# A decoder layer on one core: three re-orderings of VectorE's work in the feed-forward

## The chip, the core and the metric

The kernel runs on one core of a Trainium2 chip. A core has a matrix engine (TensorE, PE in the profile; its weight loads are PEld), three engines for element-wise work (VectorE or DVE, ScalarE or ACT, GpSimd or POOL) and a sync engine (SP) that starts transfers (DMA). Each engine works through its own list of instructions in order and waits for the others through semaphores. The metric is the device time of one execution in microseconds (us), lower is better; a kernel's time is the median of several executions.

## The reference, cut to what matters

The program is one layer of a decoder over 1024 tokens with 1024 features in float32. After attention and an output projection, the part that the change touches is the feed-forward, a squared ReLU between two matrices of 1024 x 4096 and 4096 x 1024:

```python
h = h + merged @ w_out[i]
n2 = _rmsnorm(h, g_mlp[i])     # h / sqrt(mean(h*h) + EPS) * g
h = h + jnp.square(jax.nn.relu(n2 @ w_ff1[i])) @ w_ff2[i]
```

## The kernel before

**Layout and precision.** Activations lie transposed, 128 features on the partitions and 1024 tokens along the row; `first` and `second` are the two halves of the tokens. A float32 product is made of three fast ones: every operand x is split into a rounded high part `x_hi` (a ScalarE copy) and a low part `x_lo = x - x_hi` (a subtraction on VectorE or GpSimd), and TensorE adds hi·hi, hi·lo and lo·hi in PSUM. So each operand needs a high part and then a low part before TensorE may use it.

**Seven products.** Both feed-forward matrices are multiplied as two-by-two blocks with seven products, P1 to P7, instead of eight. This needs sums of blocks. On the input's side there are seven blocks for each of four pairs of features q = 0 to 3: B11, B21, B22 straight from the input, and T1 to T4, which are sums (`t12` holds T1 and T2, `t34` holds T3 and T4). On the weights' side are the sums `s_raw`, on the output's side the sums `u_one` (P1, then P1 + P6 + P7, read out on the way), `u_two` and `c11`, `c12`, `c21`, `c22`.

**The output projection and the input blocks** (lines 2021 to 2048 on VectorE). When the projection has left pair q in PSUM, VectorE copies it to `hp` (this is h), ScalarE scales it to `n_pair` and rounds it to `b_hi`. VectorE makes four sums into `t12` and `t34`, of which the third needs the first and the fourth the third; then the four low parts `b_lo`, in the order B11, B21 with B22, T1 with T2, T3 with T4. `pair_sums(q)` adds the squares of h for the norm. For the last pair `pair_sums` stands after the low parts. ScalarE's order for the last pair is: the copies to `n_pair`, `b_hi` of B11 and of B21 with B22, the high parts of two weight sums, `b_hi` of `t12` (waits for the third sum) and of `t34` (for the fourth), the squares (`take_squares`), and then the loop over products.

**The first matrix** is done in 16 units of 256 output columns. The products of all units stand in one list, `PRODUCTS`, which begins

```python
PRODUCTS = [(0, "P1"), (0, "P2"), (1, "P1"), (1, "P2"), (0, "P6"), (0, "P5"), (0, "P7"), (1, "P6"), (0, "P4"),
            (0, "P3"), (1, "P5"), (1, "P7"), (2, "P1"), (2, "P2"), (1, "P4"), (1, "P3")]
```

and goes on in the same way. A product is 12 matmuls, three for each pair q. TensorE runs the first four products over pairs 0 to 2, then their last three matmuls each for pair 3, then all others whole. P6, P7 and P4 add onto a PSUM bank that ScalarE has to copy first (`copy_chain`, into `u_one` or `u_two`); P3 waits for `add_c22` of its unit, since that reads the bank. After product 5 TensorE sums the squares over the partitions (`square_sums`), ScalarE takes the square root of each half of the tokens into `rms` (one table load, then two instructions that raise `root_done` to 1 and 2), and VectorE inverts it (`inverse`).

The norm's scale is applied only behind the product: `relu` on VectorE computes max(c, 0) · rms, ScalarE squares (`hid_square`), VectorE makes the sums for the second matrix (`block_sums`), and SP stores the unit. `add_c11(u + 1)` waits until the store of unit u - 1 has landed, since it overwrites the same tile. VectorE's order around the norm, in the code below from `add_c11(0)` on, was written by hand.

**The second matrix** (`SECONDS`, 112 products of 12 matmuls, `second_product`) reads the stored units back. A refill k brings one block into the place that the first matrix has left: SP loads it, ScalarE rounds it (`hid_high`), VectorE takes the low part (`hid_low(0, k)`, two instructions). The refills 0 to 6 are B11, B21, T2, T1, T3, T4, B22; so refill 3 (T1) is for P5 and refill 4 (T3) for P7. The list begins (0, P1), (0, P2), (0, P6), (0, P5), (0, P7), (1, P1), (0, P4), (1, P2), (0, P3), (1, P6), (1, P5). After each product VectorE adds its two PSUM banks to h (`add_product`), and P6, P7, P4 and the later P5, P3 and P2 wait for such an add, because they go on with, or take over, a bank.

Of the kernel before, what the change touches and what calls it, by code (L numbers as in the profile page):

```python
# [27 lines left out]
ALU = mybir.AluOpType  # L28
# [70 lines left out]
def build(nc, x, p, positions, g_mix, w_in, g_cq, w_uq, g_ckv, w_ukv, w_pa, w_pb, w_out, g_mlp, w_ff1, w_ff2,  # L99
          g_ple, w_ple_gate, w_ple, g_final, out):  # L100
    _, S, D = x.shape
# [16 lines left out]
    OUT_N = D // (2 * WCOL)  # L118
# [17 lines left out]
    with ctx:  # L136
# [3 lines left out]
        def at(name, off, shape, dt=F32):  # L140
            return nc.alloc_sbuf_tensor_at(name, [P] + shape, dt, offset=base + off)
# [49 lines left out]
        hp, n_pair = at("hp", R1, [2, S]), at("n_pair", R1 + 8 * K, [2, S])  # L191
        t12, t34 = at("t12", R1 - 4 * K, [S]), at("t34", R2 - 4 * K, [S])
# [46 lines left out]
        rms = at("rms", MISC, [S])  # L239
# [46 lines left out]
        def tile_ps(half, j, n=1):  # L286
            return bank(4 * half + 2 * j, 2 * n)

        def sem(name):
            return ctx.enter_context(nc.semaphore(name))  # L290
# [88 lines left out]
        t_ready = sem("t_ready")  # L379
# [97 lines left out]
        B11, B21, B22, T1, T2, T3, T4 = range(7)  # L477
# [1203 lines left out]
        def _(dve):  # L1681
# [3 lines left out]
            def link(ins):  # L1685

                steps[0] += 1
                ins.then_inc(dve_step, 1)
                dve.wait_ge(dve_step, steps[0])

            def group(slabs=0, turn=False):
                half, done, _, free = at_.group(slabs, turn)
                complete(dve, done)
                return half
# [303 lines left out]
                at_.end(DT // 2)  # L1998

            dve.memset(sq_sum[:, :], 0.0).then_inc(sq_ready, 1)  # L2000
            def inverse(n):
                dve.wait_ge(root_done, n)
                link(dve.reciprocal(rms[:, :], rms[:, :]))

            N2_ORDER = [1, 3, 0, 2, 5, 7, 4, 6]

# [6 lines left out]
            def pair_sums(q):  # L2013
                dve.wait_ge(h_sq, q + 1)
                dve.tensor_tensor(gated[:, 0, :], gated[:, 0, :], gated[:, 1, :], ALU.add).then_inc(sq_pair, 1)
                dve.wait_ge(sq_pair, q + 1)
                dve.wait_ge(sq_ready, q + 1)
                dve.tensor_tensor(sq_sum[:, :], sq_sum[:, :], gated[:, 0, :], ALU.add).then_inc(sq_ready, 1)

            first, second = slice(0, HALF), slice(HALF, S)  # L2020
            for q in range(2 * OUT_N):
                half = group(2)
                if q:
                    dve.wait_ge(h_spilled, 16 * q)
                for c in (1, 0):
                    if c == 0:
                        dve.wait_ge(n_done, 2 * q + 1)
                    dve.tensor_copy(hp[:, c, :], tile_ps(half, c)).then_inc(h_copied, 1)
                dve.wait_ge(h_copied, 2 * (q + 1))
                dve.wait_ge(n_done, 2 * (q + 1))  # L2030
                dve.sem_inc(psum_free[half], 1)
                dve.tensor_tensor(t12[:, first], n_pair[:, 0, second], n_pair[:, 0, first], ALU.subtract).then_inc(t_ready, 1)
                dve.tensor_tensor(t34[:, first], n_pair[:, 1, second], n_pair[:, 0, second], ALU.subtract).then_inc(t_ready, 1)
                dve.wait_ge(t_ready, 4 * q + 1)
                dve.tensor_tensor(t12[:, second], n_pair[:, 1, second], t12[:, first], ALU.subtract).then_inc(t_ready, 1)
                dve.wait_ge(t_ready, 4 * q + 3)
                dve.tensor_tensor(t34[:, second], n_pair[:, 1, first], t12[:, second], ALU.subtract).then_inc(t_ready, 1)
                if q < 2 * OUT_N - 1:
                    pair_sums(q)
                for j, (src, at0, n) in enumerate(((n_pair[:, 0, first], B11, 1), (n_pair[:, 1, :], B21, 2),  # L2040
                                                   (t12[:, :], T1, 2), (t34[:, :], T3, 2))):
                    dve.wait_ge(b_hi_done, 4 * q + j + 1)
                    if j >= 2:
                        dve.wait_ge(t_ready, 4 * q + 4)
                    dve.tensor_tensor(b_lo[q][:, at0:at0 + n, :].rearrange("q a n -> q (a n)"), src,
                                      b_hi[q][:, at0:at0 + n, :].rearrange("q a n -> q (a n)").bitcast(F32),
                                      ALU.subtract).then_inc(b_lo_done, 1)
            pair_sums(2 * OUT_N - 1)

            def sums_of_blocks(u):  # L2050
# [22 lines left out]
            def add_c11(u):  # L2073
                if u == 1:
                    dve.wait_ge(h_spilled, 16 * 2 * OUT_N)
                if u >= 2:
                    dve.wait_ge(hid_stored[u % 2], 48 * (u // 2))
                dve.wait_ge(a_used, POS[u, "P2"] + 1)
                wait_chain(u, "P1")
                dve.tensor_tensor(c_out[u % 2][0][:, first], u_one[:, :], unit_bank(u, 1), ALU.add).then_inc(c11_done, 1)  # L2080
# [9 lines left out]
            def relu(u, c, part, done, src=None):  # L2090
                if src is None:
                    dve.wait_ge(done, u + 1)
                dst = c_out[u % 2][c][:, part]
                dve.scalar_tensor_tensor(dst, dst if src is None else src, 0.0, rms[:, part], ALU.max,
                                         ALU.mult).then_inc(relu_done, 1)
# [21 lines left out]
            def hid_low(i, k):  # L2117
                b = REFILL[k][0]
                for j in range(2):
                    r = 2 * (i % 2) + j  # L2120
                    dve.wait_ge(hid_hi_done, 14 * i + 2 * k + j + 1)
                    dve.tensor_tensor(b_lo[r][:, b, :], b_lo[r][:, b, :].bitcast(F32), b_hi[r][:, b, :].bitcast(F32),  # L2122
                                      ALU.subtract).then_inc(hid_lo_done, 1)

            add_c11(0)
            sums_of_blocks(1)
            add_c11(1)
            inverse(2)
            add_c22(0)
            relu(0, 0, first, c11_done)  # L2130
            relu(1, 0, first, c11_done)
            relu(0, 1, second, c22_done)
            last_sum(1)
            take_c21(0)
# [20 lines left out]
                if u + 2 < UNITS_1:  # L2155
                    sums_of_blocks(u + 2)

            hid_low(0, 3)
            latest = {}

            def add_product(o, ab):
# [23 lines left out]
            for o, (w, name) in enumerate(SECONDS):  # L2185
                add_product(o, 0)
                add_product(o, 1)
                if o == 0:
                    hid_low(0, 4)
                if o in (2, 4):  # L2190
                    hid_low(0, 4 + o // 2)
                if o in LATE_AT:
                    late_sum(LATE_AT.index(o))
                if o - 1 in HIGH_AT:
                    hid_low(*HIGH_AT[o - 1])
                if POS_2[PAIRS_2 - 1, "P6"] <= o < LAST_2 - 1:
                    h_low(o - POS_2[PAIRS_2 - 1, "P6"])
# [638 lines left out]
```

## Time and profile before

| | |
|---|---|
| median of 3 runs | 1603.19 us (1602.77 to 1603.57) |
| the profiled execution, its own time | 1601.97 us |
| its span, first to last instruction | 1600.20 us |
| TensorE busy | 1564.4 us, 98% of the span |
| VectorE, ScalarE, GpSimd busy | 1174.3, 680.0, 645.2 us |
| the chain that ended last, by engine | TensorE 91%, VectorE 6%, others 3% |
| matmuls of the first matrix (line 2704) | 849.3 to 1161.3 us, 1344 |
| matmuls of the second matrix (line 2745) | 1161.6 to 1469.0 us, 1344 |
| mean granted clock of TensorE | 0.997 of 2.4 GHz |

TensorE's busy share says little by itself, since matmuls overlap in its pipeline; what counts is where it waits. The chain that ended last is followed back from the last instruction, at each step to what released it. In a timeline row the bracket is the idle time of the engine just ahead of the instruction and what the profile takes to have ended it; a wait for several things is put down to the one that came last by the profile, which can be the wrong one. PE, DVE, ACT and POOL name the engines, L2704 is line 2704 of the kernel, and a row may hold several like instructions (x3).

### The profile page before, as it was taken

The page shows a single profiled execution, that of the slowest core. Times are in us where ns is not written, and L with a number is a line of the kernel's source. Part 1 is how long each engine was busy: PE and PEld are TensorE (multiplying, and loading weights), DVE is VectorE, ACT ScalarE, POOL GpSimd, SP SyncE. Part 2 cuts the span into 40 slices and gives each one's busy share as a digit, 9 for nine tenths or more (in the row PEclk, how much of TensorE's full clock was granted, in tenths as well). Part 3 has the DMA queues.
Part 4 walks back from the last instruction along what each step waited for, and adds up shares of the span by engine and source line. Part 5 has one row for each costly group of instructions (what it writes and reads, how often), then busy time and mean ns, then how long its engine had stood idle before and what let it go on. Part 6 is the DMA issues. An engine that isn't in the chain of part 4 may idle for free.

```text
span 1600.2 us, 22709 instructions
## 1 busy us (share of the span) xinstructions
PE 1564.4 (98%) x8512; PEld 1282.0 (80%) x8512; DVE 1174.3 (73%) x1695; ACT 680.0 (42%) x1127; POOL 645.2 (40%) x401
## 2 busy tenths in 40 slices
PE   7999999999999999999999999999999999999997
PEld 5778888788788878788887888888778888888786
DVE  7679999991766676544347777777799999998444
ACT  5432432322576668511335343343444444445223
POOL 2222542122210112022116445444789898885230
PEclk9999999999999999999999999999999999999999
DMA  5311222324400001124442454445595444421112
GB/s 169 96 40 54 93 91 92 92 90 112 118 2 2 28 15 54 54 85 165 131 140 71 145 172 145 150 158 164 210 336 187 145 145 172 161 102 40 47 59 106
DMA packets 115241, 177.47 MB, mean 111 GB/s; under 512 B 19105, under 2 KB 73377, under 8 KB 115009
## 3 DMA queue, kind: packets, MB, share of 16 engines
q1 hardware_dynamic: 111296, 162.44, 31.0%
q10 hardware_dynamic: 3680, 13.63, 2.4%
q8 instruction: 65, 1.06, 0.3%
q14 instruction: 40, 0.32, 0.1%
q0 software_dynamic: 160, 0.02, 0.0%
HBM read 123.24 MB, written 49.68 MB: 108 GB/s over the span
## 4 chain that ended last, share of the span: by engine, by line
PE 91%; DVE 6%; ACT 1%; DMA 1%; issue 1%; POOL 0%; SPq 0%; ACTq 0%; DVEq 0%
PE ps L2299 36%; PE ps L2745 18%; PE ps L2704 16%; PE ps L2574 4%; PE ps L2589 4%; PE ps L2536 2%; PE ps L2558 2%; PE ps L2444 2%; PE ps L2348 1%; PE ps L2383 1%; PE ps L2540 1%; PE ps L2405 1%; PE ps L2506 1%; DMA x_tok<-in_x_dram 1%; DVE b_lo L2122 1%
## 5 line engine op out<-in xcount | busy, mean ns | idle before, releaser
L1058 POOL TENSOR_TENSOR w_lo<-w_raw,w_hi 128x1024 fp32r<-128x1024 f32 x67 | 165.8, 2476 | 486.2 <-ACT w_hi L1213 465.8
L1132 POOL TENSOR_TENSOR a_lo<-s_raw,a_hi 128x512 fp32r<-128x512 f32 x128 | 189.6, 1489 | 95.8 <-ACT a_hi L1497 95.2
L1213 ACT ACTIVATE w_hi<-w_raw 128x1024 fp32r<-128x1024 f32 x67 | 70.9, 1059 | 345.6 <-PE ps L2299 282.5
L2704 PE MATMUL ps<-b_hi,a_hi 128*128 128x512 f32 x448 | 175.3, 391 | 4.2 <-POOL a_lo L1132 1.8
L2745 PE MATMUL ps<-b_hi,a_hi 128*128 128x512 f32 x448 | 174.4, 389 | 2.4 <-DVE h L2172 2.4
L1132 POOL TENSOR_TENSOR a_lo<-f_raw,a_hi 128x512 fp32r<-128x512 f32 x96 | 136.1, 1433 | 96.5 <-ACT a_hi L1497 96.5
L2704 PE MATMUL ps<-b_hi,a_lo 128*128 128x512 f32 x448 | 174.4, 389 | 0.0
L2745 PE MATMUL ps<-b_hi,a_lo 128*128 128x512 f32 x448 | 174.3, 389 | 0.0
L2704 PE MATMUL ps<-b_lo,a_hi 128*128 128x512 f32 x448 | 174.3, 389 | 0.0
L2745 PE MATMUL ps<-b_lo,a_hi 128*128 128x512 f32 x448 | 174.3, 389 | 0.0
L2299 PE MATMUL ps<-n_hi,w_hi 128*128 128x512 f32 x544 | 168.2, 391 | 2.4 <-ACT rel L1273 1.2
L1799 DVE TENSOR_SCALAR_CACHE_REDUCE tested<-sc,bar_i 128x384 bf16<-128x384 f32 (+2 forms) x192 | 169.0, 943 | 1.7 <-POOL sc L1074 0.6
L2299 PE MATMUL ps<-n_hi,w_lo 128*128 128x512 f32 x544 | 167.6, 389 | 0.0
L2299 PE MATMUL ps<-n_lo,w_hi 128*128 128x512 f32 x544 | 167.5, 389 | 0.0
L2172 DVE TENSOR_TENSOR h<-h,ps 128x512 f32<-128x512 f32 x224 | 142.8, 677 | 22.6 <-PE ps L2745 22.0
L2122 DVE TENSOR_TENSOR b_lo<-b_lo,b_hi 128x512 fp32r<-128x512 f32 x112 | 144.1, 1326 | 0.1
L2299 PEld LDWEIGHTS ps<-n_hi,w_hi 128*128 128x128 f32 x544 | 101.8, 188 | 25.2 <-ACT rel L1273 1.7
L2299 PEld LDWEIGHTS ps<-n_hi,w_lo 128*128 128x128 f32 x544 | 102.1, 188 | 21.4
L2299 PEld LDWEIGHTS ps<-n_lo,w_hi 128*128 128x128 f32 x544 | 102.1, 188 | 21.2
L1497 ACT ACTIVATE a_hi<-s_raw 128x512 fp32r<-128x512 f32 x128 | 78.7, 627 | 93.3 <-PE ps L2745 91.7
L2704 PEld LDWEIGHTS ps<-b_hi,a_hi 128*128 128x128 f32 x448 | 84.1, 188 | 23.9 <-POOL a_lo L1132 3.3
L2745 PEld LDWEIGHTS ps<-b_hi,a_hi 128*128 128x128 f32 x448 | 84.1, 188 | 20.8 <-issue 3.2
(354 smaller groups left out, 3112.1 us busy)
## 6 DMA issues: line engine op xcount, KB each, us to landing
f_raw<-in_w_ff_dram SPq DMA_DIRECT2D x64, 512.0 KB, 4.3
b_lo<-hid_scratch SPq DMA_DIRECT2D x112, 256.0 KB, 5.6
hid_scratch<-c_out SPq DMA_DIRECT2D x32, 512.0 KB, 3.7
w_raw<-in_w_in_dram SPq DMA_DIRECT2D x28, 512.0 KB, 3.7
hid_scratch<-t_out SPq DMA_DIRECT2D x15, 768.0 KB, 6.1
gates_scratch<-stage ACTq DMA_DIRECT2D x16, 512.0 KB, 3.5
sig_ab<-gates_scratch SPq DMA_DIRECT2D x8, 1024.0 KB, 5.9
x_tok<-in_x_dram SPq DMA_DIRECT2D x8, 512.0 KB, 10.1
```

Source lines behind the costliest of these rows:

```text
L1058: pool.tensor_tensor(lo_of(first)[:, :, :], w_raw[s][:, :, :], hi_of(first)[:, :, :].bitcast(F32), ALU.subtract).then_inc(lo_ready, 1)
L1132: pool.tensor_tensor(slot(a_lo, o), first_of(o), slot(a_hi, o).bitcast(F32), ALU.subtract).then_inc(a_lo_done, 1)
L1213: act.activation(hi_of(first)[:, :, :], w_raw[s][:, :, :], ACT.Copy).then_inc(hi_ready, 1)
L1497: act.activation(slot(a_hi, o), first_of(o), ACT.Copy).then_inc(a_hi_done, 1)
L1799: ins = dve.tensor_scalar(tested[:, at0:at0 + KEYS[i]], s_i, bar_f[:, f:f + 1], None, ALU.is_ge, ALU.add, accum_out=count_c[:, f:f + 1])
L2122: dve.tensor_tensor(b_lo[r][:, b, :], b_lo[r][:, b, :].bitcast(F32), b_hi[r][:, b, :].bitcast(F32), ALU.subtract).then_inc(hid_lo_done, 1)
L2172: dve.tensor_tensor(h[k][:, part], h[k][:, part], pair_bank(w, name, ab), ALU.add).then_inc(added, 1)
L2299: last = pe.matmul(bank(4 * half + 2 * j + t)[0:w, :], wm, xm[:, t * HALF:(t + 1) * HALF], start=(n == 0 and a and not onto), stop=(n == t ...
L2574: last = pe.transpose(bank(u % RING)[:, k * P:(k + 1) * P], prob_of(n, e)[:, at0:at0 + P], ident[:, :])
L2589: last = pe.matmul(bank(PV_BANK)[e * HEAD_DIM:(e + 1) * HEAD_DIM, a * P:(a + 1) * P], v, prob_t_of(n, e)[:, at0:at0 + P], start=(k == 0), ...
L2704: last = pe.matmul(unit_bank(u, PLACE[name]), w[o % NS][:, j, :], x[j][:, b, :], start=name in ("P1", "P2", "P5") and j == 0 and a, stop=j ...
L2745: last = pe.matmul(pair_bank(w, name, ab), x[(LAST + o) % NS][:, 2 * j + ab, :], y[r][:, b, :], start=name in ("P1", "P2", "P5") and j == ...
```

## The change

Three places on VectorE, and nothing else:

1. For the last pair (q = 3) the low part of B11 moves behind the first sum, and the low part of B21 with B22 behind the second sum. The third and fourth sum follow, then the other two low parts. The pairs 0 to 2 keep their order.
2. The reciprocal of `rms` is taken in two halves of 512 tokens. The first half waits for one square root only; behind it stand `add_c22(0)` and the two `relu` of the first token half, then the second half and the `relu` that needs it.
3. `hid_low(0, 3)` stands behind the first two `add_product` instead of ahead of them.

```diff
             dve.memset(sq_sum[:, :], 0.0).then_inc(sq_ready, 1)
-            def inverse(n):
+            def inverse(n, part=slice(0, S)):
                 dve.wait_ge(root_done, n)
-                link(dve.reciprocal(rms[:, :], rms[:, :]))
+                link(dve.reciprocal(rms[:, part], rms[:, part]))
...
-                dve.tensor_tensor(t12[:, first], n_pair[:, 0, second], n_pair[:, 0, first], ALU.subtract).then_inc(t_ready, 1)
-                dve.tensor_tensor(t34[:, first], n_pair[:, 1, second], n_pair[:, 0, second], ALU.subtract).then_inc(t_ready, 1)
-                dve.wait_ge(t_ready, 4 * q + 1)
-                dve.tensor_tensor(t12[:, second], n_pair[:, 1, second], t12[:, first], ALU.subtract).then_inc(t_ready, 1)
-                dve.wait_ge(t_ready, 4 * q + 3)
-                dve.tensor_tensor(t34[:, second], n_pair[:, 1, first], t12[:, second], ALU.subtract).then_inc(t_ready, 1)
-                if q < 2 * OUT_N - 1:
-                    pair_sums(q)
-                for j, (src, at0, n) in enumerate(((n_pair[:, 0, first], B11, 1), (n_pair[:, 1, :], B21, 2),
-                                                   (t12[:, :], T1, 2), (t34[:, :], T3, 2))):
+
+                def sum_of(out, a, b, after=0):
+                    if after:
+                        dve.wait_ge(t_ready, 4 * q + after)
+                    dve.tensor_tensor(out, a, b, ALU.subtract).then_inc(t_ready, 1)
+
+                def low_of(j, src, at0, n):
                     dve.wait_ge(b_hi_done, 4 * q + j + 1)
                     if j >= 2:
                         dve.wait_ge(t_ready, 4 * q + 4)
                     dve.tensor_tensor(b_lo[q][:, at0:at0 + n, :].rearrange("q a n -> q (a n)"), src,
                                       b_hi[q][:, at0:at0 + n, :].rearrange("q a n -> q (a n)").bitcast(F32),
                                       ALU.subtract).then_inc(b_lo_done, 1)
+
+                sum_of(t12[:, first], n_pair[:, 0, second], n_pair[:, 0, first])
+                if q == 2 * OUT_N - 1:
+                    low_of(0, n_pair[:, 0, first], B11, 1)
+                sum_of(t34[:, first], n_pair[:, 1, second], n_pair[:, 0, second])
+                if q == 2 * OUT_N - 1:
+                    low_of(1, n_pair[:, 1, :], B21, 2)
+                sum_of(t12[:, second], n_pair[:, 1, second], t12[:, first], 1)
+                sum_of(t34[:, second], n_pair[:, 1, first], t12[:, second], 3)
+                if q < 2 * OUT_N - 1:
+                    pair_sums(q)
+                    low_of(0, n_pair[:, 0, first], B11, 1)
+                    low_of(1, n_pair[:, 1, :], B21, 2)
+                low_of(2, t12[:, :], T1, 2)
+                low_of(3, t34[:, :], T3, 2)
             pair_sums(2 * OUT_N - 1)
...
             add_c11(1)
-            inverse(2)
+            inverse(1, first)
             add_c22(0)
             relu(0, 0, first, c11_done)
             relu(1, 0, first, c11_done)
+            inverse(2, second)
             relu(0, 1, second, c22_done)
...
-            hid_low(0, 3)
             latest = {}
...
                 add_product(o, 0)
                 add_product(o, 1)
                 if o == 0:
+                    hid_low(0, 3)
                     hid_low(0, 4)
```

## Rows read from the trace of the kernel before

**Rows 1.** The chain that ended last, pieces: start us, us, what.

```profile
892.13 6.79 DMA hid_scratch<-t_out
...
903.58 0.59 ACT u_two L1555
...
904.30 242.38 PE ps L2704 x1068
```

**Rows 2.** TensorE's timeline: start us, us, engine, line, operation, count [idle before <-releaser].

```profile
858.52 0.50 PE L2704 MATMUL ps<-b_hi,a_hi 128*128 128x512 f32 x1 [0.92 <-DVE b_lo L2045]
...
861.84 0.39 PE L2704 MATMUL ps<-b_hi,a_hi 128*128 128x512 f32 x1
...
879.12 0.47 PE L2704 MATMUL ps<-b_hi,a_hi 128*128 128x512 f32 x1 [1.76 <-POOL a_lo L1132]
...
1168.69 0.47 PE L2745 MATMUL ps<-b_hi,a_hi 128*128 128x512 f32 x1 [1.52 <-DVE h L2172]
...
1190.58 0.39 PE L2745 MATMUL ps<-b_hi,a_hi 128*128 128x512 f32 x1
```

**Rows 3.** VectorE's timeline, 871 to 882 us.

```profile
871.75 6.55 DVE L2003 RECIPROCAL rms<-rms 128x1024 f32<-128x1024 f32 x1 [2.60 <-ACT rms L1580]
...
878.34 0.69 DVE L2084 TENSOR_TENSOR c_out<-u_one,ps 128x512 f32<-128x512 f32 x1
...
878.94 2.63 DVE L2094 SCALAR_TENSOR_TENSOR c_out<-c_out,rms 128x512 f32<-128x512 f32 x3
```

**Rows 4.** VectorE's timeline, 852 to 860 us.

```profile
852.67 1.79 DVE L2033 TENSOR_TENSOR t<-n_pair 128x512 f32<-128x512 f32 x1
...
856.20 1.67 DVE L2037 TENSOR_TENSOR t<-n_pair,t 128x512 f32<-128x512 f32 x1
...
857.79 1.81 DVE L2045 TENSOR_TENSOR b_lo<-n_pair,b_hi 128x512 fp32r<-128x512 f32 x2
```

**Rows 5.** GpSimd's timeline, 856 to 857 us.

```profile
855.57 1.74 POOL L1132 TENSOR_TENSOR a_lo<-s_raw,a_hi 128x512 fp32r<-128x512 f32 x1
```

**Rows 6.** GpSimd's timeline, 872 to 880 us.

```profile
872.32 3.79 POOL L1132 TENSOR_TENSOR a_lo<-s_raw,a_hi 128x512 fp32r<-128x512 f32 x3 [1.07 <-ACT a_hi L1497]
...
876.06 3.76 POOL L1132 TENSOR_TENSOR a_lo<-f_raw,a_hi 128x512 fp32r<-128x512 f32 x3
```

**Rows 7.** ScalarE's timeline, 856 to 861 us.

```profile
856.20 1.06 ACT L1532 ACTIVATE b_hi<-t 128x1024 fp32r<-128x1024 f32 x1 [1.68 <-DVE t L2035]
...
858.87 1.90 ACT L1515 ACTIVATE gated<-hp 128x2048 f32<-128x2048 f32 x1
...
860.67 0.58 ACT L1555 ACTIVATE u_one<-ps 128x512 f32<-128x512 f32 x1
```

**Rows 8.** ScalarE's timeline, 869 to 872 us.

```profile
869.15 1.28 ACT L1580 ACT_TABLE_LOAD   x1
...
870.45 1.27 ACT L1580 ACTIVATE rms<-ps,cols 128x512 f32<-128x512 f32 x2
```

**Rows 9.** Groups of VectorE's reciprocals by shape, whole span: count | busy us, mean ns | idle.

```profile
L2003 DVE RECIPROCAL rms<-rms 128x1024 f32<-128x1024 f32 x2 | 13.1, 6554 | 5.9 <-ACT rms L1638 3.3 <-ACT rms L1580 2.6
...
L1915 DVE RECIPROCAL inv_f<-ones 128x64 f32<-128x64 f32 x2 | 1.1, 548 | 0.0
```

**Rows 10.** VectorE's timeline, 1166 to 1192 us.

```profile
1166.66 1.28 DVE L2122 TENSOR_TENSOR b_lo<-b_lo,b_hi 128x512 fp32r<-128x512 f32 x2
...
1189.49 2.47 DVE L2172 TENSOR_TENSOR h<-h,ps 128x512 f32<-128x512 f32 x4
```

**Rows 11.** Windows: length, busy (x) of PE, PEld, DVE, ACT, POOL, PEclk, DMA, GB/s.

```profile
389.00:392.00 3.00, 3.00 (x10) 2.52 (x10) 0.20 (x1) 0.57 (x3) 0.98 (x1) 0.52 0.16 27
...
878.00:882.00 4.00, 2.88 (x13) 2.38 (x14) 3.96 (x6) 0.00 (x0) 1.82 (x2) 1.00 0.00 0
...
1164.00:1191.00 27.00, 25.48 (x112) 20.78 (x112) 26.96 (x35) 15.45 (x28) 20.84 (x15) 1.00 0.95 362
```

**Rows 12.** TensorE's timeline, 385 to 389 us.

```profile
385.67 3.85 PE L2464 MATMUL ps<-ones,rms_c 1*128 1x1 f32 x32
```
## The prediction

> **What bounds the kernel now.** I read the page first, then TensorE's timeline for its idle places, then the timelines of the other three engines around each place, and last the chain that ended last. The page gives TensorE nearly all of that chain (the table above), and its rows include one piece of 242.38 us with 1068 matmuls and no break [rows 1], 0.227 us for each. So the end moves only where TensorE waits, and the change aims at three such waits [rows 2]: 0.92 us at 858.52 for a low part, 1.76 us at 879.12, and 1.52 us at 1168.69 for a sum into h. Together 4.2 us are at stake, 0.26% of the time.
>
> Two of these rows need a second look. The wait at 879.12 is put down to GpSimd's a_lo, but product 9, (0, "P3"), also waits for add_c22(0), which runs from 878.34 to 879.03 behind the 6.55 us reciprocal [rows 3]; 879.03 and 879.12 fit, so the reciprocal is what holds it. The other is a wait that the change does not name. At 904.30 TensorE waits for ScalarE's u_two copy of 903.58 to 904.16, at the end of a chain that runs back without slack through VectorE's add after unit 0's store has landed (6.79 us from 892.13), VectorE's four block sums and its ReLUs to the reciprocal [rows 1]. Whatever TensorE gains before 904.30 is lost there unless VectorE's chain is earlier too, and whatever that chain loses moves all behind it, since the unbroken piece starts there.
>
> **One rule read from the rows.** VectorE's operations with two SBUF inputs and GpSimd's take turns. VectorE's sum of 0.6 us that began at 856.20 ended at 857.87, 0.56 us after GpSimd's operation of 855.57 ended at 857.31 [rows 4, 5]. The first of the three ReLUs at 878.94 did the same: the three took 2.63 us, and the last GpSimd operation ended at 879.82, which leaves 0.55 us for the first and 0.6 us for each of the others [rows 3, 6]. The reciprocal is not held up, and neither is an add that reads PSUM (0.69 us at 878.34, inside GpSimd's run).
>
> **Part 1, low parts between the sums of the last pair.** The work is the same, only its order changes. The first low part takes the turn of today's second sum and ends at 852.67 + 1.79 = 854.46 [rows 4]. The second sum takes the next turn and ends near 856.2. The second low part, 1024 wide, gets the turn after 857.31 and needs about 1.1 us (the two low parts take 1.81 us together today [rows 4]): 858.4 instead of 859.60. Both b_hi pieces are long there, so their waits cost nothing. The third and fourth sum then run without GpSimd, to 859.0 and 859.7. The third ended at 856.2 today, where ScalarE starts its copy at 856.20 [rows 7].
>
> TensorE ran dry at 858.52 - 0.92 = 857.60, so its last matmul of 0.39 us was issued at 857.2 and the next could be at 857.45. The first product's three matmuls of the last pair run there at once, the nine of the other three products start at 858.5, and the next product could follow at 860.6, against 861.84 [rows 2]: 1.2 us gained. On ScalarE, however, stand in order the two copies of the sums (1.06 us each), the squares (1.90) and the copy u_one of the first product (0.58) [rows 7]. They now run at 859.0, 860.0, 861.0 and 862.8, and u_one ends at 863.4, not 861.25. Product 4, (0, "P6"), waits for that copy: it starts at 863.5, not 861.84. The wait for low parts goes, a longer one of 2.9 us comes, and TensorE is 1.7 us late.
>
> What is late next: the pair sum waits for the squares (862.85; today it follows two more low parts of 1.1 us at 861.8), so VectorE's sums for unit 1 and the a_hi that need them are 1.1 us later. The square root needs both these (ScalarE's order; its table load of 1.28 us follows the previous copy without idle time, so I take it to run ahead of the semaphore) and the square sums on TensorE (1.75 us later). The first half of rms is there at about 871.1 today and the second at 870.45 + 1.27 = 871.72 [rows 8]; the first then comes at 872.25, **+1.1 us**, or +1.75 if the load waits for the semaphore.
>
> **Part 2, the reciprocal in halves.** From 64 to 1024 columns it grows from 548 to 6554 ns [rows 9], 6.26 ns a column, so a half is 3.35 us and two are 0.15 us dearer than one. The first half waits for one root only, 0.6 us sooner. It runs from 872.3 to 875.6, and add_c22(0) ends at 876.35. TensorE wants product 9 at about 879.0 (late from part 1), so the 1.76 us wait is gone, yet product 9 begins within 0.2 us of today: part 1 has eaten what part 2 frees.
>
> Behind the add stand two ReLUs, then the second half, then the third ReLU. GpSimd's six low parts run from 872.32 to 879.82 today, 1.25 us each [rows 6], and 1.1 to 1.6 us later after the change, so both ReLUs now fall inside its run. The first ends between 877.0 and 877.95, by where in a GpSimd operation it arrives; the second 1.8 us later; the second half ends at 882.1 to 883.1, the third ReLU at 882.75 to 883.75, against 878.94 + 2.63 = 881.57 [rows 3]. VectorE's chain is **1.2 to 2.2 us later; I take 1.7**, the middle, as either turn order is as near. All of it goes through block sums, store and u_two to 904.30; TensorE arrives some 0.25 us sooner there and waits about 2.4 us.
>
> **Part 3, hid_low(0, 3) after the first two sums into h.** No DMA moves with it. Its two operations take 1.28 us at 1166.66 [rows 10]; without them the first add ends 1.25 us sooner and so does the wait of 1.52 us. The refill is then done at 1166.66 + 1.25 + 1.28 = 1169.2, before product 3 that needs it: product 2 starts at 1167.45 and takes 12 x 0.227 us, to 1170.2. But VectorE is busy for 26.96 of the 27 us from 1164 to 1191 [rows 11] and does the same work in the same time, so later adds do not come sooner. The one that ends at 1189.49 + 0.68 = 1190.17 [rows 10] feeds product 10 at 1190.58 [rows 2]; with 0.13 us from the release to the matmul (as from u_two's end at 904.17 to 904.30 [rows 1]), TensorE can be only 0.28 us ahead there, and restarting costs about 0.1 (a first matmul after a wait takes 0.47 us, not 0.39). **-0.15 us**; -1.25 if VectorE's sums get that much shorter, by other turns with GpSimd.
>
> **Sum:** +1.7 - 0.15 = +1.55 us. The profiled execution's own time was 1601.97 us (span 1600.20 and 1.77 around it), so 1603.5 for its like; the median of the runs shown lies 1.22 us higher, at 1603.19, and so the forecast is 1604.7 us.
>
> **A rule against the change.** From 385.67 on TensorE issued 32 matmuls of a single column over 3.85 us [rows 12]; then, from 389 to 392 us, the granted clock was 0.52, about the 1.2 GHz level, and 10 matmuls were issued in place of 13. Around the 1.76 us wait it stayed at 1.00, the 2.4 GHz level [rows 11]. The Trainium skill ("TensorE: Matmul & The Clock Gate", section "HAM oscillation — how this bites in real kernels") says that waits between bursts of matmuls can throw the engine back to half rate, each time anew. By that both new waits would be paid for again, at the price worked out for the clock rival below, and the sum would be +4.95 us; by the row at 879 they would not, and it stays as it is. I go by the row, since its wait is of the same kind.
>
> **Rivals.**
> - *Main case (0.65):* as above, +0.6 to +2.8 us, 1603.8 to 1606.0. The waits change places; the last is set by VectorE.
> - *No turns lost (0.15):* the ReLUs fall between GpSimd's operations. For: two of today's three ReLUs meet none [rows 3]. Against: they started 0.9 us before the end of GpSimd's run and would start over 4 us before it, and its six operations leave no gap [rows 6]. The two take 1.2 us, not 2.5 to 3.4; the reciprocals and the third ReLU end at 881.55, as today, and the time is 1603.0.
> - *Gain kept (0.1):* the same, and part 3 keeps its 1.25 us as VectorE's sums up to 1190 meet fewer GpSimd operations: 1601.9 to 1602.5. Against it: VectorE's 26.96 busy us.
> - *Clock (0.08), the other side:* TensorE drops to half rate in a new wait. Price by the row: 3 us at 0.52 lose 1.45 us, with the way back 1.7. One drop gives 1606.4, two 1608.1. It decides as soon as a wait brings the granted clock down; for it, these waits are longer than the 1.76 us that did not.
> - *Anything else (0.02).*
>
> **Numbers.** What a measurement of this kernel can tell from no change is about 0.2%, 3.2 us, so 1600.0 to 1606.4 counts as the same. Faster than that needs three quarters of the 4.2 us to go for good: 0.02. Slower: the two-drop clock case, half of the one-drop case and the tail of the main case, 0.07. Same: 0.91. The range of 1602.0 to 1606.3 takes in the main case with the table load's upper bound and the two cheaper cases.
>
> **What would show it.** Right: a TensorE wait near 860.6 to 863.5 put down to u_one; none at 879; one of 2 us or more near 905 on u_two; ReLUs of 1.3 us or more between two reciprocals of 3.35 us; waits at the products 4 and 10 of the second matrix in place of the one at 1168.69. Wrong: TensorE at product 4 without a wait (then the chain gains, not loses), u_two no later than 904.2, or matmuls 0.43 us apart after a wait.

## The result: 2.7 us slower, part of it TensorE at half rate

The changed kernel takes 1605.99 us (median of 15 runs, 1605.09 to 1608.15), the kernel before 1603.31 us (15 runs beside it). The difference of the medians is +2.68 us. The recorded ratio, which has an estimator of its own, is 1.0019 [1.0012, 1.0026] (the two medians give 1.0017): slower. The forecast was 1604.7 us, no measurable change. One run of the kernel before, beside e9 to e11 below, took twice as long as all others (3169.77 us), and no number here includes it.

The profiled execution took 1605.95 us, with a span of 1604.1. Profiled executions reach the feed-forward at moments of their own: its first matmul starts at 849.28 us before and at 849.65 after. So a place "+1.56" below means: counted from the first matmul of the feed-forward in the same profile, and compared with the kernel before.

First TensorE's timeline of the changed kernel (line 2717 is the first matrix, line 2758 the second); these rows answer [rows 2].

```profile
863.76 0.47 PE L2717 MATMUL ps<-b_hi,a_hi 128*128 128x512 f32 x1 [2.63 <-issue]
...
880.83 0.39 PE L2717 MATMUL ps<-b_hi,a_hi 128*128 128x512 f32 x1
...
907.48 0.47 PE L2717 MATMUL ps<-b_hi,a_hi 128*128 128x512 f32 x1 [2.01 <-ACT u_two L1555]
...
1172.25 0.47 PE L2758 MATMUL ps<-b_hi,a_hi 128*128 128x512 f32 x1 [0.28 <-DVE h L2184]
...
1178.15 0.47 PE L2758 MATMUL ps<-b_hi,a_hi 128*128 128x512 f32 x1 [0.20 <-DVE h L2184]
```

All three waits that the change aimed at have shrunk or gone. The 0.92 us for a low part is missing, product 9 (880.83) has no bracket, and the 1.52 us at the head of the second matrix have become 0.28 and 0.20. Two others have come: 2.63 us at product 4, and 2.01 us at product 18, where the kernel before waited 0.41:

```profile
904.30 0.47 PE L2704 MATMUL ps<-b_hi,a_hi 128*128 128x512 f32 x1 [0.41 <-ACT u_two L1555]
```

The waits alone nearly balance (4.6 us before, 5.1 now); what does not is what TensorE did behind them. Windows of the changed kernel (length; busy time and count of PE, PEld, DVE, ACT, POOL; granted clock; DMA):

```profile
864.00:866.00 2.00, 2.00 (x6) 1.53 (x6) 1.97 (x2) 0.18 (x1) 1.31 (x1) 0.56 0.03 8
866.00:868.00 2.00, 2.00 (x7) 1.55 (x6) 2.00 (x3) 0.60 (x1) 1.27 (x1) 0.59 0.00 0
868.00:870.00 2.00, 2.00 (x10) 1.64 (x9) 1.90 (x4) 1.20 (x3) 0.02 (x1) 1.00 0.00 0
...
908.00:910.00 2.00, 2.00 (x7) 1.58 (x6) 1.96 (x2) 0.38 (x1) 2.00 (x2) 0.65 0.00 0
910.00:912.00 2.00, 2.00 (x6) 1.53 (x5) 1.93 (x2) 0.00 (x0) 1.13 (x1) 0.50 0.47 103
912.00:914.00 2.00, 2.00 (x10) 1.64 (x10) 1.72 (x3) 1.12 (x2) 0.79 (x1) 1.00 0.79 287
```

PE reads 2.00 us busy in all of them, and the column says nothing. The counts do: 6 or 7 matmuls where a window at full clock has 10, at a granted clock of 0.50 to 0.65. That is the lower level, 1.2 GHz, through all or most of the window; I call it half rate, and one such stretch a drop. It lasts some 3 us behind each wait. The chain of the changed kernel shows the price of the second: its longest piece is the same 1068 matmuls as in [rows 1], 242.38 us there, and now

```profile
907.35 0.14 issue
907.48 243.96 PE ps L2717 x1068
```

1.58 us longer without a wait in it. Behind product 4 TensorE loses 1.70 us: that product starts at +1.56, the next one at +3.26. Only a part of these 1.70 us reaches the end, since TensorE has to wait at product 18 in any case (see e4).

### The profile page after: what moved, and what is told of

It reads as the page before. It is cut to its first block, busy times and chain, and to the rows that moved or that the text cites. A ratio compares the mean times of both kernels' runs of the same rounds, so it can differ in the third digit from the quotient of the medians.

```text
span 1604.1 us, 22711 instructions
## 1 busy us (share of the span) xinstructions
PE 1568.0 (98%) x8512; PEld 1284.5 (80%) x8512; DVE 1176.8 (73%) x1696; ACT 680.4 (42%) x1127; POOL 644.5 (40%) x401
## 4 chain that ended last, share of the span: by engine, by line
PE 90%; DVE 6%; issue 1%; ACT 1%; DMA 1%; POOL 0%; SPq 0%; ACTq 0%; DVEq 0%
PE ps L2312 36%; PE ps L2758 18%; PE ps L2717 16%; PE ps L2587 4%; PE ps L2602 4%; PE ps L2549 2%; PE ps L2571 2%; PE ps L2457 2%; PE ps L2361 1%; PE ps L2396 1%; PE ps L2553 1%; PE ps L2418 1%; PE ps L2519 1%; DVE b_lo L2134 1%; DMA x_tok<-in_x_dram 1%
## 5 line engine op out<-in xcount | busy, mean ns | idle before, releaser
L1132 POOL TENSOR_TENSOR a_lo<-s_raw,a_hi 128x512 fp32r<-128x512 f32 x128 | 186.1, 1461 | 99.4 <-ACT a_hi L1497 98.7
```

Source lines behind the costliest of these rows:

```text
L1132: pool.tensor_tensor(slot(a_lo, o), first_of(o), slot(a_hi, o).bitcast(F32), ALU.subtract).then_inc(a_lo_done, 1)
```

## The experiments

Each version ran 11 times (the change 15 times), beside 26 to 33 runs of the kernel before on the same chip (15 for the change). "Time" is the difference of the medians; the other columns are places as defined above (products of the first matrix; the last column is product 24 of the second).

| version | time, us | ratio | product 4 | product 9 | 18 | 30 | second matrix |
|---|---|---|---|---|---|---|---|
| the change | +2.68 | 1.0019 [1.0012, 1.0026] | +1.56 | +1.35 | +2.82 | +4.41 | +3.81 |
| e1, part 1 alone | +2.42 | 1.0017 [1.0008, 1.0026] | +1.57 | +1.08 | +1.51 | +1.51 | +1.54 |
| e2, part 2 alone | +1.19 | 1.0007 [0.9998, 1.0016] | -0.02 | -1.93 | +0.88 | +2.48 | +2.45 |
| e3, part 3 alone | -0.73 | 0.9997 [0.9988, 1.0006] | -0.01 | 0.00 | +0.02 | -0.01 | -0.42 |
| e4, change and filler | +1.27 | 1.0008 [0.9999, 1.0017] | +1.58 | -0.24 | +1.38 | +1.36 | +0.79 |
| e5, ScalarE's order | +3.10 | 1.0021 [1.0011, 1.0030] | -1.18 | -2.75 | +1.98 | +4.75 | +4.54 |
| e6, halves, ReLUs last | +0.93 | 1.0006 [0.9997, 1.0015] | -0.01 | -1.93 | +0.19 | +0.19 | +0.17 |
| e7, halves and filler | +1.00 | 1.0006 [0.9997, 1.0015] | -0.01 | -1.93 | +0.33 | +0.21 | +0.72 |
| e8, halves, sums, refill | -2.90 | 0.9983 [0.9974, 0.9992] | -0.02 | -1.93 | -2.26 | -2.28 | -2.35 |
| e9, sums, refill | -0.95 | 0.9995 [0.9986, 1.0004] | -0.02 | -0.01 | -0.57 | -0.69 | -0.71 |
| e10, change and sums | +0.23 | 1.0000 [0.9991, 1.0009] | +1.58 | +1.38 | +0.69 | +0.59 | +0.45 |
| e11, all that helped | -2.58 | 0.9984 [0.9975, 0.9993] | -1.23 | -2.80 | -2.14 | -2.13 | -2.58 |

### e1 to e3: each part alone

The edits are those of the change, one at a time. e1, the low parts:

```diff
+                sum_of(t12[:, first], n_pair[:, 0, second], n_pair[:, 0, first])
+                if q == 2 * OUT_N - 1:
+                    low_of(0, n_pair[:, 0, first], B11, 1)
...
```

> Part 1 alone (low parts of the last pair between the sums; the reciprocal whole, the refill where it was). Theory (ScalarE's queue): product 4 starts 1.6 us later than before, behind a TensorE wait of about 2.6 us; the square root comes 2 us later, and with it the reciprocal, product 9 and product 18: +1.5 to +2.5 us on the time, with a half-rate stretch after the long wait. Rival (the reciprocal's halves carry the whole loss): product 4 at most 0.3 us later and the time within 0.5 us of before.

e2, the halves:

```diff
-            inverse(2)
+            inverse(1, first)
             add_c22(0)
...
             relu(1, 0, first, c11_done)
+            inverse(2, second)
```

> Part 2 alone (reciprocal in halves). Theory (turns between VectorE and GpSimd): no wait at product 9, which starts 2 us earlier, but the two ReLUs between the halves take 1.2 us or more each, and u_two and product 18 come 0.8 us later, after a TensorE wait of 3 us; +0.8 us without, +2.3 us with a half-rate stretch behind it. Rival (the halves are a gain by themselves, part 1 spoils it): product 18 earlier by 0.5 us or more and the time 1 to 2 us below before.

e3, the refill:

```diff
-            hid_low(0, 3)
...
                 if o == 0:
+                    hid_low(0, 3)
```

> Part 3 alone (hid_low(0, 3) behind the first two sums into h). Theory (VectorE sets the pace up to 1190 us): the wait at product 2 of the second matrix shrinks from 1.5 to 0.3 us, waits at products 4 and 10 come in its place, and -0.15 to -0.7 us are left. Rival (the wait is simply gone): -1.25 us at product 10 and in the time.

Part 1 loses by itself: the low parts are in time and product 4 is 1.57 us late. Part 2 frees product 9 by 1.93 us and still brings product 18 later, by 0.88, behind a wait of 3.34 us. Part 3 gains 0.42 us in its profile; the interval of its ratio includes 1. Two profiles side by side, TensorE's timeline and windows; first e1,

```profile
864.99 0.47 PE L2716 MATMUL ps<-b_hi,a_hi 128*128 128x512 f32 x1 [2.61 <-issue]
```
```profile
866.00:868.00 2.00, 2.00 (x10) 1.67 (x9) 2.00 (x2) 0.00 (x0) 0.84 (x2) 1.00 0.04 8
```

and then e2:

```profile
906.81 0.47 PE L2705 MATMUL ps<-b_hi,a_hi 128*128 128x512 f32 x1 [3.34 <-ACT u_two L1555]
```
```profile
908.00:910.00 2.00, 2.00 (x6) 1.54 (x6) 1.97 (x2) 0.00 (x0) 2.00 (x2) 0.50 0.03 9
```

Behind the same wait as in the change, 2.61 us against 2.63, e1's profile keeps the full clock; e2's falls to 0.50 and loses 1.6 us more (+0.88 at product 18, +2.48 at product 30). So a wait of this length sometimes brings the half rate and sometimes not. e1's median lies 0.9 us above what its profile lost, as it would if other executions of it fell behind the wait; that is argued, not shown. (The mean granted clock of its 11 runs is indeed lower than that of the kernel before, 0.9959 against 0.9970, but its profile has a longer drop than the kernel before near 390 us, ahead of the feed-forward, so the mean does not tell where.)

### e4 and e7: the waits filled with work

In the change (e4) and in part 2 alone (e7) TensorE computes a few more products into a PSUM bank that it would otherwise leave idle; no result uses them.

```diff
+            def fill(n, o):
+                pe.wait_ge(a_lo_done, o + 1)
+                for _ in range(n):
+                    pe.matmul(bank(4 * (OUT_GROUP % 2) + 3), a_hi[o % NS][:, 0, :], b_hi[0][:, B11, :], start=True, stop=True)
...
+            fill(11, 4)
...
+                if o == POS[2, "P7"]:
+                    pe.wait_ge(root_done, 2)
+                    fill(8, o)
```

(e7 has only the second call, with 13.)

> The whole change, with 11 matmuls that nothing reads ahead of product 4 and 8 ahead of product 18, both into an idle PSUM bank, so that TensorE issues matmuls while it waits. Theory (the waits cost twice, since the clock falls after them): both products start as soon as in the changed kernel, their matmuls keep 0.227 us, product 5 comes 1.7 us earlier, the square root 1.5 us earlier, product 18 1 to 1.5 us earlier and product 19 another 1.5 us: the profiled span falls by 2 to 3 us below the changed kernel's 1604.1, and the time by 1 to 2.5 us, since not every run need have both drops. Rival (the chain over VectorE and the store alone sets product 18, the clock costs nothing): the time of the changed kernel, 1605.5 to 1606.5 us.

> The kernel with the halves alone, plus 13 matmuls ahead of product 18 whose sums no product uses, so that TensorE stays busy through most of that wait. Theory (the 1.5 us that follow the wait are half rate after an idle stretch): granted clock 1.00 through the microseconds after product 18, product 18 about 0.9 us later than before and product 19 also 0.9, not 2.4; the median 0.3 to 1.2 us below that of the halves alone. Rival (what follows the wait is something else than idle time, a late operand or contention): product 19 still 1.5 us further behind than product 18.

Windows of e4 around the two places:

```profile
866.00:868.00 2.00, 2.00 (x11) 1.64 (x10) 2.00 (x2) 0.00 (x0) 0.93 (x1) 1.00 0.03 8
...
908.00:910.00 2.00, 2.00 (x11) 1.63 (x10) 1.93 (x3) 0.25 (x1) 2.00 (x2) 1.00 0.00 0
```

The clock stays up, product 4 starts no later than in the change (+1.58), and the 3.0 us between +3.81 and +0.79 are gone, for 19 matmuls more. But not all of the 3.0 us is the clock. Unit 0's store, which lies in the chain to product 18, was shorter too. The chain of the change has

```profile
895.13 6.97 DMA hid_scratch<-t_out
```

and that of e4

```profile
895.93 6.04 DMA hid_scratch<-t_out
```

That is 0.93 us, and not the filler's doing at product 18, which runs after the store has landed. What is left is 2.1 us: 1.6 behind product 18, and 0.5 that the first drop costs through the square sums (they bring the first reciprocal 0.9 us later in the change than in e4, and the third ReLU 0.5 us later). So in these two profiles 2.1 of the change's 3.81 us are the clock.

The medians differ by less, 2.68 against 1.27, and the two intervals overlap; how much of these 1.41 us is the store is not known. They fit a half rate that the executions do not all share: the mean granted clock is 0.9961 over the 15 runs of the change, and 0.9970 both over e4's runs and over the 33 of the kernel before beside them. Run by run this mean is a blunt count, since it takes in half rate at other places: e2's profile reads 0.997 with a drop in it, and the change's five runs at 0.997 still lie 1.8 to 3.2 us above the kernel before. In e7 nothing falls behind product 18 either (+0.33, product 19 at +0.21). That it came 0.5 us sooner than expected is the store again: 6.1 us from issue to landing, 6.92 in e2.

### e5: what holds product 4

The change with one move on ScalarE: the squares and `u_one` of the first product go ahead of the copies of the two late sums.

```diff
                     first_hi(5)
+                    take_squares()
+                    copy_chain(0, "P1")
                 for j, (t, at0) in enumerate(((t12, T1), (t34, T3))):
...
-            take_squares()
...
-                if name in ("P1", "P6", "P7"):
+                if name in ("P1", "P6", "P7") and o:
```

> The changed kernel with one move on ScalarE: the squares of the last pair and the copy u_one of the first product stand ahead of the copies of the third and fourth sum. Places are against the kernel before, each counted from its own first product. Theory (ScalarE's queue: the copy that TensorE waits for stands behind two copies that the later sums hold back): no wait of a microsecond at product 4, which starts 0.5 to 1.3 us earlier than before instead of 1.6 later, and no matmuls at half rate behind it; product 9 about 2 us earlier; a wait at product 18 that starts it 0.5 to 1.5 us later. Rival (the low parts and the pair sum themselves are late, so something else than the queue holds product 4): product 4 still 1 us or more later than before.

ScalarE's timeline, then TensorE's, of e5:

```profile
855.26 1.90 ACT L1533 ACTIVATE gated<-hp 128x2048 f32<-128x2048 f32 x1
859.16 0.60 ACT L1515 ACTIVATE u_one<-ps 128x512 f32<-128x512 f32 x1 [2.00 <-PE ps L2718]
859.87 2.01 ACT L1552 ACTIVATE b_hi<-t 128x1024 fp32r<-128x1024 f32 x2
```
```profile
861.49 0.40 PE L2718 MATMUL ps<-b_hi,a_hi 128*128 128x512 f32 x1
...
907.11 0.77 PE L2718 MATMUL ps<-b_hi,a_hi 128*128 128x512 f32 x1 [4.47 <-ACT u_two L1515]
```

For product 4 the theory holds: no wait, -1.18 us, which is also the 1.2 us that the prediction saw on TensorE without ScalarE's queue. All of the gain, and product 9's too, is then lost in one wait of 4.47 us at product 18, which comes later than expected (its two ReLUs still take turns with GpSimd, and the store took 7.25 us) and is followed by 2.8 us of loss at half rate. The version with the better product 4 is as slow as the change: TensorE came earlier to a place that VectorE sets.

### e6: what the halves cost

The kernel before, with both halves ahead of all three ReLUs.

```diff
-            inverse(2)
+            inverse(1, first)
             add_c22(0)
+            inverse(2, second)
             relu(0, 0, first, c11_done)
```

> The kernel before with the reciprocal in halves, the second half right behind the first add into c22, and all three ReLUs behind it; nothing else of the change. Theory (the halves by themselves cost nearly nothing; the 0.9 us that product 18 lost with the halves alone came from two ReLUs that took turns with GpSimd): product 9 about 2 us earlier without a wait, product 18 within 0.3 us of the kernel before, behind a wait of 2.0 to 2.6 us; if half rate follows that wait, up to 1.5 us later from product 19 on, else nothing: 1603 to 1604.5 us. Rival (the cost lies in the halves, or in the add between them, not in the ReLUs): product 18 again 0.8 us later or more.

VectorE's and TensorE's timelines of e6:

```profile
880.52 3.07 DVE L2094 SCALAR_TENSOR_TENSOR c_out<-c_out,rms 128x512 f32<-128x512 f32 x3
```
```profile
906.46 0.47 PE L2705 MATMUL ps<-b_hi,a_hi 128*128 128x512 f32 x1 [2.65 <-ACT u_two L1555]
```

Three ReLUs in 3.07 us, where e2's first two alone take 3.19, and product 18 at +0.19 instead of +0.88. The store took 6.9 us in both, so it has no part in this. So the halves cost nearly nothing; the place of the ReLUs did. The wait of 2.65 us again leaves the clock at 1.00. The median is +0.93 all the same, with an interval that includes 1; what its other executions lost is not shown.

### e8 and e9: the chain to product 18 made shorter

Between the ReLUs and unit 0's store VectorE also makes three sums of weight blocks for unit 2, which are not needed yet. e8 moves them behind `block_sums(0)`, on top of e6's order and part 3; e9 is the same with the reciprocal whole.

```diff
-            sums_of_blocks(2)
             for u in range(1, UNITS_1):
                 block_sums(u - 1)
+                if u == 1:
+                    sums_of_blocks(2)
```

> The kernel before with the reciprocal in halves, the three ReLUs behind both, the refill later as in the change, and unit 2's three block sums moved behind unit 1's part of the next block of sums, out of the chain that leads to unit 0's store and to product 18. Theory (VectorE's chain from the reciprocal to unit 0's store sets product 18): the chain gets three sums of 0.69 us shorter, product 9 and product 18 both 1.5 to 2.2 us earlier, no wait of 2 us, and the refill's 0.4 us come on top: 1600.5 to 1602 us, below both kernels. Rival (a low part from GpSimd or the store sets product 18 as soon as the chain is shorter, or the moved sums are late for their own products): less than 0.7 us gained, 1602.5 us or more.

> The kernel before with unit 2's three block sums behind unit 1's part of the block sums and the refill later; the reciprocal stays whole, ahead of the first add into c22. Places are against the kernel before, each counted from its own first product. Theory (TensorE takes what both VectorE places give, the add behind the reciprocal and the chain to unit 0's store): the 1.76 us wait at product 9 stays, product 18 only 0.3 to 0.5 us earlier than before (its whole wait of today), the refill's 0.4 us on top: 1602.3 to 1603 us. Rival (the halves are not needed for the gain of the last version): product 18 1.5 us earlier or more, 1601 us.

VectorE's timeline of e8, then TensorE's:

```profile
889.68 0.69 DVE L2115 TENSOR_TENSOR t_out<-c_out,t_out 128x512 f32<-128x512 f32 x1
890.29 0.68 DVE L2055 TENSOR_TENSOR s_raw<-f_raw 128x512 f32<-128x512 f32 x1
```
```profile
903.09 0.47 PE L2706 MATMUL ps<-b_hi,a_hi 128*128 128x512 f32 x1 [0.20 <-ACT u_two L1555]
```

The last sum of unit 0 (line 2115) now stands ahead of the moved ones, the wait at product 18 is 0.20 us, and the version beats both kernels: 1600.34 us, 2.90 below the kernel before and, by the two differences, 5.6 below the change. Of the 2.26 us at product 18 1.87 are VectorE's (the store is issued that much sooner) and 0.68 a shorter store (6.11 us against 6.79; see the last section); 0.3 go again to a ReLU behind it that takes a turn with GpSimd. e9 shows that the halves are needed for it: with the wait of 1.77 us left at product 9 only 0.69 us arrive behind product 18. By these two profiles the reciprocal in halves is worth 1.6 us once the chain behind it is short enough, and nothing by itself (e2).

### e10 and e11: the change with the chain made shorter, and everything at once

e10 is the change with e8's move of the sums. e11 is e5 with both halves ahead of the ReLUs, `last_sum(1)` behind the last ReLU of unit 0, and the same move.

```diff
-            last_sum(1)
             take_c21(0)
             add_c12(0)
             relu(0, 0, second, c12_done)
-            sums_of_blocks(2)
+            last_sum(1)
```

> The whole change with one move on top: unit 2's three block sums behind unit 1's part of the block sums. Theory (product 18 was held by VectorE's chain, the wait at product 4 by ScalarE's queue, and the two don't depend on each other): product 4 still 1.4 to 1.7 us later than before behind a wait of 2.6 us; no wait of 2 us at product 18, which comes 0.2 us earlier to 0.2 later where no half rate follows product 4, and 1.2 to 1.6 later where it does; 1602.2 to 1604.5 us, 1.5 to 3.5 us below the change as it is. Rival (the chain to product 18 is set by something behind the root, the store or a low part from GpSimd): product 18 still 1 us later than before without half rate behind product 4, and still a wait of 2 us there.

> All that helped at once: low parts between the sums, ScalarE's squares and u_one ahead of the copies of the sums, the halves with all three ReLUs behind them, the last sum of unit 1 and the sums of unit 2 later, the refill later. Theory (with the low parts moved TensorE reaches product 18 about 1.2 us sooner, but the square root comes some 0.7 us later than in the version with halves, sums and refill alone, and the last sum gives 0.6 us back): product 18 again 1.9 to 2.5 us earlier than before, now behind a wait of 1 to 2 us, 1600 to 1601.5 us, within 1 us of that version. Rival (the low parts' 1.2 us arrive): product 18 3 us earlier or more, below 1599.8 us.

e10's TensorE timeline and windows:

```profile
865.60 0.47 PE L2718 MATMUL ps<-b_hi,a_hi 128*128 128x512 f32 x1 [2.63 <-issue]
```
```profile
868.00:870.00 2.00, 2.00 (x6) 1.51 (x6) 2.00 (x3) 0.60 (x1) 1.28 (x1) 0.50 0.00 0
```

One move on VectorE takes some 2.5 us off the change, by the two differences, though the wait at product 4 and the half rate behind it (+1.58, then +3.30 from product 6 on) are all still there: product 18 has no wait left to lose. At +0.69 it came earlier than the 1.2 to 1.6 us that I gave for a run with half rate, and that is the store: it took 6.00 us here, and with the change's 6.97 product 18 would have come at about +1.45, behind a wait of 0.8 us. e11 gets its 1.23 us at product 4 and gives them back in a wait of 1.19 us at product 18; it is no faster than e8. Part 1 bought nothing here even with e5's order on ScalarE; e11 moves the last sum too, so this compares whole versions and not part 1 alone.

## Why the prediction was wrong

**The step that failed** is the one under the rule against the change: "by the row at 879 they would not, and it stays as it is. I go by the row, since its wait is of the same kind." That row had a wait of 1.76 us, and I had forecast 2.9 and 2.4. So the sum had the clock at nothing. The half rate came behind both waits, as the rival "Clock" had it: the matmuls there are 0.43 us apart, the prediction's own sign of being wrong, and TensorE loses 1.70 and 1.58 us where the rival gave 1.7 each. I had given that rival 0.08. It was not all right either: it added both drops up, and of the first only 0.5 us reaches the end (e4). In the profile the clock is 2.1 of the 3.81 us; its share of the median's 2.68 is less well known: 1.41 us by e4, and less if e4's shorter store is a part of that.

What is left of the profile's loss without the clock is 1.7 us, against a sum of +1.55. That this fits is partly luck: VectorE's chain was 0.4 us later than I took, the store 0.2 us longer, and part 3 gained 0.5 us more.

The rule of the Trainium skill ("TensorE: Matmul & The Clock Gate", section "HAM oscillation — how this bites in real kernels"), that waits between bursts can throw TensorE back each time anew, is borne out by these rows; that waits of 2.61 and 2.65 us went without (e1, e6) is as much part of them.

**The bound for no change** was also too wide: I had put it at 0.2%, and with 15 runs a side the interval reached 0.07% to either side, so 0.19% can be told from nothing.

**Part 1** went as worked out, nearly to the tenth, up to the drop. ScalarE's timeline of the changed kernel, for [rows 7, 8]:

```profile
859.38 1.06 ACT L1532 ACTIVATE b_hi<-t 128x1024 fp32r<-128x1024 f32 x1 [4.50 <-DVE t L2036]
...
861.29 1.89 ACT L1515 ACTIVATE gated<-hp 128x2048 f32<-128x2048 f32 x1
863.09 0.58 ACT L1555 ACTIVATE u_one<-ps 128x512 f32<-128x512 f32 x1
...
870.57 1.28 ACT L1580 ACT_TABLE_LOAD   x1
872.82 1.27 ACT L1580 ACTIVATE rms<-ps,cols 128x512 f32<-128x512 f32 x2 [0.97 <-PE ps L2693]
```

The copy waits 4.50 us for the third sum, and the squares and `u_one` stand behind it. With this profile's own start (0.36 us) taken off, `u_one` ends at 863.3 (forecast 863.4) and product 4 starts at 863.4 (863.5). The table load did run ahead of the wait: the wait of 0.97 us stands behind it. That wait is the clock's second cost, since TensorE's square sums were late by it. Without the drop, in e4, the first reciprocal starts at 872.26 on the scale of before (e4's own start, 1.68 us later, taken off), and 872.3 was forecast. VectorE's timeline of e4:

```profile
873.94 3.35 DVE L2003 RECIPROCAL rms<-rms 128x512 f32<-128x512 f32 x1 [2.02 <-ACT rms L1580]
...
884.67 0.69 DVE L2106 SCALAR_TENSOR_TENSOR c_out<-c_out,rms 128x512 f32<-128x512 f32 x1
```

**Part 2.** VectorE's timeline of the changed kernel, for [rows 3], and GpSimd's, for [rows 6]:

```profile
873.54 3.35 DVE L2003 RECIPROCAL rms<-rms 128x512 f32<-128x512 f32 x1 [2.98 <-ACT rms L1580]
876.93 0.69 DVE L2096 TENSOR_TENSOR c_out<-u_one,ps 128x512 f32<-128x512 f32 x1
877.54 2.85 DVE L2106 SCALAR_TENSOR_TENSOR c_out<-c_out,rms 128x512 f32<-128x512 f32 x2
880.30 3.34 DVE L2003 RECIPROCAL rms<-rms 128x512 f32<-128x512 f32 x1
883.68 0.90 DVE L2106 SCALAR_TENSOR_TENSOR c_out<-c_out,rms 128x512 f32<-128x512 f32 x1
```
```profile
876.84 3.00 POOL L1132 TENSOR_TENSOR a_lo<-s_raw,a_hi 128x512 fp32r<-128x512 f32 x2 [0.86 <-ACT a_hi L1497]
879.80 4.23 POOL L1132 TENSOR_TENSOR a_lo<-f_raw,a_hi 128x512 fp32r<-128x512 f32 x3
```

Halves of 3.35 us, as forecast. Two ReLUs take 2.85 us where 1.2 would do, and GpSimd's operations beside them grow from 1.25 to between 1.4 and 1.5 us each, so the taking of turns was right, and both sides pay. The wait at product 18 is 2.01 us (forecast 2.4), and that it is so near is luck: with the drop both sides came later than forecast, TensorE 1.2 us after the kernel before and not 0.25 ahead of it, and product 18 at +2.82 and not +1.7. Product 9 has no wait but starts at +1.35, not within 0.2 us: the half rate again, since in e4 it is at -0.24. In e4 the third ReLU ends 2.1 us later than before where I took 1.7, the size that I had too small; e4's store of 6.04 us gives 0.75 back. In the change it ends 2.65 us later.

**Part 3** had the right waits and the wrong size: -0.15 was forecast, -0.62 came in the change (+4.43 to +3.81) and -0.42 alone. I had held that no later sum into h could come sooner; some did. One turn with GpSimd is shorter. VectorE's timelines of the kernel before and of e3:

```profile
1186.75 1.11 DVE L2122 TENSOR_TENSOR b_lo<-b_lo,b_hi 128x512 fp32r<-128x512 f32 x1
```
```profile
1188.25 0.83 DVE L2122 TENSOR_TENSOR b_lo<-b_lo,b_hi 128x512 fp32r<-128x512 f32 x1
```

Counted from the first matmul both start at the same time, and up to there the times of VectorE's operations agree within 0.03 us. GpSimd's operation beside it ends 0.56 us after this start before (1187.31) and 0.28 us after it in e3 (1188.53), and the low part ends 0.55 us behind that in both. So the sums behind it come 0.28 us sooner, and with the 0.28 us that the prediction had this makes the 0.54 us by which product 10 of the second matrix starts earlier.

## What to carry to other kernels

A wait that is removed is worth what is left of it at the next place where the engine must stop, so look for that place first: here VectorE's chain to product 18 set it, and one move there (three sums that nobody needed yet) turned a change that lost 2.7 us into one that loses nothing, and with the right order of the ReLUs and the low parts left alone into a gain of 2.9. Before an operation is moved ahead on one engine, list who on the other engines waits in order behind its neighbours. And ask of every wait of 2 us or more on TensorE what rate the matmuls behind it will run at: here three waits of up to 1.76 us cost their length alone, and behind the two that took their place the profile shows TensorE 1.7 and 1.6 us slower on top.

## What the runs showed of the hardware

- **Half rate behind a wait.** In the feed-forward it followed waits of 2.01 and 2.63 (the change), 2.63 (e10), 3.34 (e2) and 4.47 us (e5); it did not follow 2.08 (e7, at product 2 of the second matrix), 2.61 (e1) and 2.65 (e6), nor any of 1.77 or less. Length alone does not decide it between 2 and 2.7 us; what else does stays open.
- **A store of two lengths.** Unit 0's store, the same 768 KB, took 6.79 to 7.25 us in seven profiles (before, the change, e1, e2, e3, e5, e6) and 6.00 to 6.11 in six (e4, e7, and e8 to e11), with nothing between. It lies in the chain to product 18. All four versions with the moved sums have the short one, so in them it may be a part of the gain and not chance: there SP issues the next load of weight blocks 1.13 us behind the store, in all others 0.93 or 0.94. e4 and e7 are among these others and have the short one too, so the cause stays open, and with one profile for each version so does how often either length comes.
